# FFN, mixer and merge chunks as whole tiles of three 256-column products, with two buffers moved by 64 bytes

## What was changed

All chunks of `piece` go to `whole_piece`. The sums are then finished in PSUM: `low_copy` goes, and VectorE takes a pair of tiles with one operation instead of two or more. The token chunks (`v`, `av`) keep their pair form. `STAGGER` (ahead of `h_split`) goes from 1472 to 192 bytes, 64 bytes are put behind `act_split`, the region `C`, where `merged` lies, is moved to the same offset modulo 256 from `w_split` as `h_split`, and the early weights lie 64 bytes further in their homes. The core of the diff (the ScalarE and VectorE callers of the other stages are changed alike):

```diff
         raw = place("raw", [128, RAW_SLOTS, 2048])
+        w_split_at = top[0]
         w_split = place("w_split", [128, SPLIT_SLOTS, 2, 1024], f32r)
...
-        STAGGER = 1472
+        STAGGER = 192
         region(STAGGER)
         h_split = place("h_split", [128, KT, 2 * T], f32r)
         ACT_SPLIT = top[0]
         act_split = place("act_split", [128, KT, 2 * T], f32r)
+        region(64)
...
+        top[0] += (w_split_at + STAGGER - top[0]) % 256
         C = region(REGION)
...
-        early_at = (C + KT * T * 4, ACT_SPLIT + KT * T * 4)
+        early_at = (C + KT * T * 4 + 64, ACT_SPLIT + KT * T * 4 + 64)
...
 def narrow_chunk(n, q, bank, rhs, pieces=4, need=None, between=None, after=1):
...
-                    piece(n.plus(p), p, 4, (bank, bank + 1), rhs, pieces, need)
+                    whole_piece(n.plus(p), p, 4, (bank,), rhs, 4 * pieces - 1, need)
...
 def wide_chunk(n, q, bank, rhs, pieces=8, need=None, after=2, between=None):
...
-                    piece(n.plus(p), p, 2, range(bank, bank + 4), rhs, pieces, need)
+                    whole_piece(n.plus(p), p, 2, (bank, bank + 2), rhs, 2 * pieces - 1, need)
...
 def second_chunk(norm, n, q):
...
-                    piece(n.plus(p), p, 2, range(4, 8), h_split, 8)
+                    whole_piece(n.plus(p), p, 2, (4, 6), h_split, 15)
...
-            def low_copy(q, bank, last, tiles=2):
-
-                act.wait_ge(piece_used, last.value(USED_CREDIT + 1))
-                act.wait_ge(pair_combined, q.value(PAIR_CREDIT - 1))
-                nc.scalar.activation(low[:, q.slot(2), 0:tiles, :], ps[:, bank:bank + tiles, T:2 * T],
-                                     ACT.Copy).then_inc(low_ready, 1)
...
-            def combine(q, bank, out, tiles=2, by=None):
-
-                dve.wait_ge(low_ready, q.value(1))
-                ins = tt(out, ps[:, bank:bank + tiles, 0:T], low[:, q.slot(2), 0:tiles, :], ALU.add)
-                if by is not None:
-                    ins.then_inc(vector_step, steps.one())
-                    dve.wait_ge(vector_step, steps.all())
-                    ins = tt(out, out, bcast(by[:, :], tiles), ALU.mult)
-                ins.then_inc(pair_combined, 1)
...
+            def summed(last):
+
+                dve.wait_ge(piece_used, last.value(USED_CREDIT + 1))
+
+            def take_scaled(last, bank, out):
+
+                summed(last)
+                tt(out, tiles_of(bank), bcast(pre_scale[:, :]), ALU.mult).then_inc(pair_combined, 1)
```

More of the change, by code:

```diff
@@ L563, in build, with low_turn @@
         CHUNKS2 += [(kind, j) for j in range(4) for kind in ("aq", "ak", "av")]
+        BY_TOKEN = [c for c, (kind, _) in enumerate(CHUNKS2) if kind in ("v", "av")]
+        def low_turn(c):
+            return 0 if c is None else 1 + BY_TOKEN.index(c)
         block = ctx.enter_context(nc.Block())
@@ L675, in _ @@
         def _(pe):
[L676 to L695, removed]
             def whole_tile(hi, lo, cols, out, rhs, k, start, stop):
@@ L965, in _ @@
                             pe.wait_ge(pair_combined, PAIR_CREDIT + qdown1[g] + 2 * c - 2)
-                        piece(Step(down1[g] + m), p, 2, range(4 * c, 4 * c + 4), act_split, 6, need)
+                        whole_piece(Step(down1[g] + m), p, 2, (4 * c, 4 * c + 2), act_split, 11, need)
                     wide_chunk(Step(down1[g] + 12), Step(qdown1[g] + 4), 0, act_split, pieces=6)
@@ L1306, in _, with y_squares @@
                 first_mixer(n)
[L1308 to L1315, removed]
+            def y_squares(norm, q, q0, y):
+                square(norm, q, pair_combined, PAIR_CREDIT + q0 + q + 1, y[:, 2 * q:2 * q + 2, :])
                 if q < GAINED:
@@ L1352, in out_product @@
                     before(n)
-                    for c, r in out_ends(pieces, n):
-                        wide_end(Step(q0 + 2 * c), 4 * (c % 2), Step(n0 + out_lasts(pieces)[c]), r)
                     if norm is not None:
                         for c, r in out_ends(pieces, n - 1):
-                            y_squares(norm, 2 * c + r, y)
+                            y_squares(norm, 2 * c + r, q0, y)
             def last_chunk(norm, y, next_piece=None):
@@ L1364, in last_chunk @@
                         split(Step(next_piece + p))
-                summed = 8 * (len(GROUPS1) - 2 + (3 if norm == N_POSTF2 else 0)) + 7
-                square(norm, 6, y_summed, summed, y[:, 12:14, :])
-                square_last(norm, ((closing_added, POST[norm] // 2 + 1), (y_summed, summed + 1)),
+                before = POST[norm] // 2
+                square(norm, 6, y_summed, 2 * before + 1, y[:, 12:14, :])
+                square_last(norm, ((closing_added, before + 1), (y_summed, 2 * before + 2)),
                             (y[:, 14, :], y[:, 15, :]))
@@ L1392, in gate_end @@
             def gate_end(n0, q0, chunk, p):
-                if p in (3, 4):
-                    r = p - 3
-                    low_copy(q0.plus(r), 2 * r, n0.plus(7))
                 if p in (4, 5):
@@ L1408, in val_end @@
             def val_end(n0, q0, chunk, first, p):
-                if p in (3, 4):
-                    r = p - 3
-                    low_copy(q0.plus(2 + r), 4 + 2 * r, n0.plus(15))
                 if p in (4, 5):
@@ L1447, in up_chunks @@
                         gate_end(n0, q0, chunk, 7)
[L1449 to L1454, removed]
             first = 0
             for g, n in enumerate(GROUPS1):
[L1458 to L1461, removed]
+                up_chunks(g, first, None, lambda p: None, skip=0 if g else 8)
                 with act.Fori(1, n) as i:
@@ L1477, in gate_rows @@
                     act.wait_ge(pair_combined, qG2 + PAIR_CREDIT - 1)
-                    slot = Step(qG2).slot(2)
+                    slot = low_turn(None) % 2
                     for part, source in enumerate((ps[0:64, 4, T:2 * T], ps[64:128, 4, 0:T])):
@@ L1504, in chunk_end_2 @@
                 if o == 4 and kind in ("v", "av"):
-                    bank, last = 2 * ((c + 1) % 2), Step(last_of(piece2, c))
+                    bank, last, turn = 2 * ((c + 1) % 2), Step(last_of(piece2, c)), low_turn(c)
                     act.wait_ge(piece_used, last.value(USED_CREDIT + 1))
@@ L1509, in chunk_end_2 @@
                     for s in range(2):
-                        ins = nc.scalar.activation(low[:, q.slot(2), s, :], ps[:, bank + s, T:2 * T], ACT.Copy,
+                        ins = nc.scalar.activation(low[:, turn % 2, s, :], ps[:, bank + s, T:2 * T], ACT.Copy,
                                                    scale=pre_col[:, s:s + 1])
                     ins.then_inc(low_ready, 1)
-                elif o == 4 and c > 1:
-                    low_copy(q, 2 * ((c + 1) % 2), Step(last_of(piece2, c)))
                 elif o == 5 and kind in ("q", "k"):
@@ L1630, in merge_end @@
                 q = turn.times(8).plus(qY2 + c)
-                if o == 4:
-                    low_copy(q, 2 * ((c + 1) % 2), turn.times(24).plus(Y2 + MERGE_LAST[c]))
-                elif o == 5 and c < 4:
+                if o == 5 and c < 4:
                     gate = (gate_pair, squares)[c // 2][:, c % 2, :, :]
@@ L1666, in relu_end @@
                                          gate_conv[:, 2 * r:2 * r + 2, :], ACT.Copy).then_inc(unit_hi, 1)
-                if p in (3, 4) and not late:
-                    low_copy(Step(q + p - 3), 4 * (c % 2) + 2 * (p - 3), Step(n + 7))
             for g in range(4):
@@ L1681, in _ @@
                             relu_end(g, c - 1, p)
-                        elif g and p in (3, 4):
-                            wide_end(Step(qM2 + 16 * g - 2), 4, Step(M2 + 64 * g - 1), p - 3)
                 out_product(M2 + 64 * g + 32, qM2 + 16 * g + 8, 8, N_POSTF2 if g == 3 else None, y,
@@ L1774, in split, with combine_tokens @@
                 tt(lo, raw[:, slot, half:half + 1024], hi.bitcast(f32), ALU.subtract).then_inc(lo_ready, 1)
-            def combine(q, bank, out, tiles=2, by=None):
-                dve.wait_ge(low_ready, q.value(1))
-                ins = tt(out, ps[:, bank:bank + tiles, 0:T], low[:, q.slot(2), 0:tiles, :], ALU.add)
-                if by is not None:
-                    ins.then_inc(vector_step, steps.one())
-                    dve.wait_ge(vector_step, steps.all())
-                    ins = tt(out, out, bcast(by[:, :], tiles), ALU.mult)
-                ins.then_inc(pair_combined, 1)
-            def combine_tokens(q, bank, out):
-                dve.wait_ge(low_ready, q.value(1))
+            def summed(last):
[3 more added lines that the diff above has]
+                tt(out, tiles_of(bank), bcast(pre_scale[:, :]), ALU.mult).then_inc(pair_combined, 1)
+            def combine_tokens(c, bank, out):
+                turn = low_turn(c)
+                dve.wait_ge(low_ready, turn + 1)
                 dve.wait_ge(pre_col_loaded, 16)
                 for s in range(2):
-                    ins = stt(out[:, s, 0:T], ps[:, bank + s, 0:T], pre_col[:, s:s + 1], low[:, q.slot(2), s, :],
```

(72 more changed lines are left out.)

## The program it belongs to

```python
def first_block(x, ...):
    h = rms_norm(x, norm_mix_pre);  u = h @ w_in                  # 2048 x 4352
    y = concat([short_conv(u_a), conformer_conv(u_b), pool(u_c)]) @ w_out
    x = x + rms_norm(y, norm_mix_post)
    h = rms_norm(x, norm_ffn_pre)
    up = causal_depthwise_conv(h @ w_up, conv_w) + conv_b         # 2048 x 11264
    gate, val = split(up)
    x = x + rms_norm((silu(gate) * val) @ w_down, norm_ffn_post)  # 5632 x 2048
def second_block(x, ...):
    proj = rmsnorm(x, norm_mix_pre) @ w_in                        # 2048 x 11272
    # mLSTM (4 heads of 256) and block attention (8 heads of 128) on slices of proj
    merged = sigmoid(g_m) * (h_m @ w_branch_m) + sigmoid(g_a) * (h_a @ w_branch_a)
    x = x + rmsnorm(merged @ w_out, norm_mix_post)
    u = square(relu(rmsnorm(x, norm_ffn_pre) @ w_up))             # 2048 x 8192
    x = x + rmsnorm(u @ w_down, norm_ffn_post)                    # 8192 x 2048
```

## The kernel as it stood

| what | value |
|---|---|
| time, median of three | 2479.66 us |
| profiled execution's own time; its span | 2478.45 us; 2476.2 us |
| TensorE busy in matmuls | 2455.0 us (99%), 15394 matmuls |
| VectorE busy | 1744.4 us (70%) |
| ScalarE busy | 1277.6 us (52%) |
| mean granted TensorE clock | 0.998 |
| DMA | 459.10 MB, mean 185 GB/s |
| chain that ended last | TensorE 90%, VectorE 7%, ScalarE 1% |

### Profiler output for the unedited kernel

How to read it: one execution, slowest core, us unless ns; L and a number is a source line. 1 busy time by engine, 2 the same in 40 slices (tenths; PEclk the granted TensorE clock), 3 DMA queues, 4 the chain that set the end, 5 groups by cost and what they waited for, 6 DMA issues and landing times.

```text
span 2476.2 us, 38802 instructions
## 1 busy us (share of the span) xinstructions
PE 2455.0 (99%) x15394; PEld 2203.6 (89%) x15394; DVE 1744.4 (70%) x2277; ACT 1277.6 (52%) x1627; POOL 36.8 (1%) x35
## 2 busy tenths in 40 slices
PE   9999999999999999999999999999999999999999
PEld 9999988888888888888888888899988888888887
DVE  8998587865776578797777766664875665665665
ACT  6445655544554455666654445445544444444454
POOL 0000100000000000100000000001000000000001
PEclk9999999999999999999999999999999999999999
DMA  8565555555555555565655566655565655655652
GB/s 290 176 192 174 175 187 187 186 193 192 187 191 187 187 187 189 160 195 171 187 165 180 176 187 192 187 187 186 158 202 187 187 188 190 191 194 188 187 187 102
DMA packets 308052, 459.10 MB, mean 185 GB/s; under 512 B 14789, under 2 KB 156370, under 8 KB 307922
## 3 DMA queue, kind: packets, MB, share of 16 engines
q1 hardware_dynamic: 304112, 456.34, 56.9%
q10 hardware_dynamic: 3810, 0.94, 0.2%
HBM read 455.15 MB, written 2.11 MB: 185 GB/s over the span
## 4 chain that ended last, share of the span: by engine, by line
PE 90%; DVE 7%; ACT 1%; issue 1%; DMA 0%; SPq 0%; DVEq 0%; ACTq 0%
PE ps L693 26%; PE ps L691 22%; PE ps L694 13%; PE ps L690 11%; PE ps L699 3%; PE ps L701 3%; PE ps L700 3%; DVE w_split L1763 3%; DVE conv_b L1766 2%; PE ps L795 1%; PE ps L793 1%; PE ps L735 1%; PE ps L736 1%; PE ps L739 1%; PE ps L796 1%
## 5 line engine op out<-in xcount | busy, mean ns | idle before, releaser
L1763 DVE TENSOR_TENSOR w_split<-raw,w_split 128x1024 fp32r<-128x1024 f32 (+1 forms) x856 | 1045.0, 1224 | 683.1 <-ACT w_split L1135 680.9
L1135 ACT ACTIVATE w_split<-raw 128x1024 fp32r<-128x1024 f32 x853 | 900.3, 1058 | 983.8 <-PE ps L691 798.1
L693 PE MATMUL ps<-h_split,w_split 128*128 128x512 f32 x1802 | 710.3, 399 | 0.2
L691 PE MATMUL ps<-h_split,w_split 128*128 128x512 f32 x1590 | 617.6, 388 | 0.0
L694 PE MATMUL ps<-h_split,w_split 128*128 128x256 f32 x1802 | 506.5, 281 | 0.0
L690 PE MATMUL ps<-h_split,w_split 128*128 128x256 f32 x1590 | 439.4, 276 | 0.0
L693 PE MATMUL ps<-act_split,w_split 128*128 128x512 f32 x1004 | 393.2, 398 | 0.5 <-DVE scaled L1763 0.3
L694 PEld LDWEIGHTS ps<-h_split,w_split 128*128 128x128 f32 x1802 | 338.8, 188 | 59.0
L690 PEld LDWEIGHTS ps<-h_split,w_split 128*128 128x128 f32 x1590 | 298.9, 188 | 75.7
L693 PEld LDWEIGHTS ps<-h_split,w_split 128*128 128x128 f32 x1802 | 338.4, 188 | 10.6 <-DVE w_split L1763 0.8
L691 PE MATMUL ps<-act_split,w_split 128*128 128x512 f32 x868 | 337.1, 388 | 0.0
(11 more groups left out here) (301 smaller groups left out, 2956.1 us busy)
## 6 DMA issues: line engine op xcount, KB each, us to landing
raw<-w_up SPq DMA_DIRECT2D x152, 1024.0 KB, 5.1
raw<-w_in SPq DMA_DIRECT2D x114, 1024.0 KB, 5.3
raw<-w_down SPq DMA_DIRECT2D x108, 1024.0 KB, 5.0
raw<-w_out SPq DMA_DIRECT2D x32, 1024.0 KB, 5.0
raw<-w_in SPq DMA_DIRECT2D x16, 512.0 KB, 5.0
raw<-w_branch_m SPq DMA_DIRECT2D x8, 1024.0 KB, 5.7
raw<-w_branch_a SPq DMA_DIRECT2D x8, 1024.0 KB, 5.6
outT<-x SPq DMA_DIRECT2D x7, 256.0 KB, 2.1
```

Source lines behind the costliest of these rows:

```text
L691: last = nc.tensor.matmul(wide, hi[:, cols], rhs[:, k, :], start=False, stop=end)
L693: nc.tensor.matmul(wide, hi[:, cols], rhs[:, k, :], start=first, stop=False)
L1135: nc.scalar.activation(split_home(n)[0], raw[:, slot, half:half + 1024], ACT.Copy).then_inc(hi_ready, 1)
L1763: return nc.vector.tensor_tensor(out, a, b, op)
```

## Timing with the edit

Run time went down by 0.98%.

The changed kernel took 2455.64 us, the median of four executions (2448.36 to 2457.98), against 2479.51 us of the kernel before: a ratio of 0.9902, with a 95% interval of 0.989 to 0.9914. Run again beside the later experiments it took 2468.86 us (six executions, 2443.12 to 2478.9) against 2478.43 us: 0.9939, 0.9898 to 0.998. It is faster, by 10 to 24 us, and it spreads over 36 us where the kernel before stays within 7. The ratios leave out executions more than 1.5% above a kernel's fastest (four of ten in the first experiment, two of five in the fifth, at the same granted clock as the others), while medians and ranges are of all executions.

The account below looks back on a forecast made before the run. TensorE, busy 99% of the span, was taken to bound the kernel; 20 us gained on `h_split`, 15 us lost on `act_split` and a few us from `merged` and boundaries gave 2479.7 - 12, about 2468 us, 8 times in 10 between 2440 and 2500.

Parts of the forecast that it names:

- TensorE's pace per tile decides: Changed chunks, 5,264 tiles: TensorE's time per weight tile counts, 0.346 us as a pair against 0.340 to 0.356 whole.
- the freed engines give little: Work taken off ScalarE and VectorE, busy 52% and 70%: a few us at stage boundaries at most.
- `h_split` keeps the fast pace and `act_split` the slow one: Likeliest case for the changed tiles: 3,392 on `h_split` gain 20 us, 1,872 on `act_split` lose 15 us.
- a fast tile gains 0.006 us: Changed tiles: 0.340 us whole against 0.346 us as a pair; 32 us if all 5,264 were fast.
- the 2448 us put down for that case: Every changed tile at 0.340 us: 32 us would go, to 2448 us or a little less.
- wide pieces (four tiles across two banks) might be what is slow: Rival: 3,920 wide tiles lose 31 us, 1,344 narrow ones gain 8 us, 2502 us; slower overall given 0.26.
- the moved buffers bring relief: Moved buffers give some relief from the slow pace: a few us from `merged` and from the boundaries.
- The 4 us foreseen for it: The 256 tiles that read `merged` would gain 4 us at the fast pace.

Follow-up runs that it names:

- the first experiment: The kernel before with each tile of a changed chunk cut into three products, still one tile to a bank, copies, combines and addresses unchanged: 2490.02 us, ratio 0.9993.
- the fifth: The changed kernel with its address moves undone, all chunks still in whole form: 2469.76 us, median of five executions, ratio 0.9904.

## Looking back

### Why the prediction missed

**The main cause.** A weight tile as three products of 256 columns has two paces on TensorE, 0.340 and 0.353 us, on either side of the 0.347 us of a pair (one product of 512 columns and one of 256). The changed kernel is faster because most of its products run in the fast pace: in the profiled execution 3,407 of 19,200 are slow. All fast, the 5,264 changed tiles give back 5,264 x 0.0072 = 38 us; the slow products cost 15.1 us, of which the kernel before already paid 7.5 us in the tiles that it had in three products. That is 38 + 7.5 - 15.1 = 30 us, against 29.9 us between the profiled executions. When another execution of the same instructions had 10,070 slow products, its span was 30.8 us longer, and the gain was gone (2478.9 us).

**That TensorE's pace per tile decides, and the freed engines give little: right.** TensorE is busy 99% before and after. With the tiles cut in three and every copy, combine and address left as before, the time already reached 2458.23 us at its quickest and 2506.43 us at its slowest; less what the slow products lost its profiled span comes to 2431.8 us, against 2431.2 and 2432.3 us of two executions of the changed kernel. So about 1 us at most is left for the freed engines, the shared banks and the moves together.

**That `h_split` keeps the fast pace and `act_split` the slow one: this step failed.** The prediction took 20 us of gain on 3,392 tiles less 15 us of loss on 1,872, because in the trace of before tiles on `act_split` and `merged` in the two `w_out` products were slow and tiles on `h_split` in the first mixer fast. But that was the pace of stretches, not of places. The trace of before already has the other pace on the same buffer, the same line and the same product `w_out`, in windows 229.5 to 240 us and 246 to 290 us:

```profile
L699 PE MATMUL ps<-act_split,w_split 128*128 128x256 f32 x31 | 8.6, 276 | 0.0
...
L699 PE MATMUL ps<-act_split,w_split 128*128 128x256 f32 x126 | 35.4, 281 | 0.0
```

In the second FFN after the change both `act_split` and `h_split` ran at 276 ns a product in one execution and at 281 ns in another, with the same code and addresses. The loss of 15 us on `act_split` did not come; the forecast gain of 12 us was half of the 24 us measured.

**That a fast tile gains 0.006 us: too small.** The pair's 0.346 us was read in the middle of a chunk, where the order of its two products alternates from tile to tile. At the head of each chunk four tiles in a row begin with the wide product and take 0.353 us; over 1,902 tiles in a row it is 0.3472, against 0.3400 in the fast pace, so the gain is 0.0072 us a tile. So with every tile fast 38 us go and not 32, and one execution at 2443.12 us lies below the 2448 us put down for that case.

**How much was luck.** Which stretches run slow differs from execution to execution. Six later executions of the changed kernel had a median of 2468.86 us, next to the 2468 us forecast: that is luck, for the one of them that was profiled has both buffers at both paces.

**That wide pieces (four tiles across two banks) might be what is slow: wrong as a cause.** The 1,920 wide tiles of the second FFN ran wholly fast or wholly slow. The price was also too high: slow, the stage took 731.7 us against 719.9 us before and 705.2 us fast, so a slow tile loses 6 ns against a pair and not 8. (The sum put down for this case, 2479.7 + 31 - 8, is 2503 us and not 2502.)

**That the moved buffers bring relief: not shown for the time.** The kernel before with the moved addresses alone took 2480.4 us against 2478.78 us without them, with `merged` still at 281 ns a product. The 4 us foreseen for it came in the changed kernel (that stage went from 95.2 to 91.3 us), where the fast stretch that begins at 1412 us runs on through it.

The Trainium skill, in TensorE: Matmul & The Clock Gate, section Back-to-back issue gap, gives isolated gaps of 262 cycles for 256 columns and 518 for 512. An estimate from that page makes a pair 780 cycles and three products 786, 2.5 ns a tile dearer, or 13 us more in all. The trace has the pair at 347 ns and the three products at 340 or 353 ns, and the measurement decides. The Trainium skill, in SBUF — State Buffer, section Who interferes with whom, gives TensorE two independent read ports, for the moving operand and for weights. Read so that the moves should not matter, the moves alone agree with it (ratio 1.0007), while the long stretch that was fast only with them leaves the question open.

### What to carry to other kernels

Before a pace measured in one stretch is carried to another, ask whether it belongs to the operands or to that stretch: look for the same instruction at another duration elsewhere in the trace at hand (here `act_split` at 276 and 281 ns in one product), and in a second execution. Where a form of product has two paces, more executions are needed than for a steady one, and adding up what the slow products lose (here 4.4 ns each) explains the spread before any theory about buffers does. When the bottleneck engine is 99% busy, the start-to-start time of its products is the term to get right, over a whole stretch and not over a few tiles.

### What the runs showed of the hardware

- A stream of loads and products of 256 columns ran at 113 or 118 ns a product at a granted clock of 1.00, uniformly over hundreds of microseconds: 5,783 products in a row at 113.3 ns in one execution of the changed kernel, 5,879 at 117.8 ns in the other. The pairs of 512 and 256 columns showed one pace, 0.3472 us a tile, with 0.353 us where four tiles in a row begin with the wide product.
- The pace is kept until the stream halts or another product comes between. A wait can turn it or leave it: in the changed kernel a wait of 0.43 us for weights, with no other product in between, turned it from fast to slow at 347 us; with the tiles cut and all else as before, a wait of 0.44 us at 345 us left it fast. One product of 128 columns put in ahead of each chunk turned it chunk after chunk; two in a row did not. That fits a dependence on an even or odd place in the row of products, though not of each tile: a tile has three products, so neighbouring tiles begin at an even and an odd place, and they run at one pace. The width of the extra product was not varied, so a dependence on the shift in time is not excluded. What in the chip causes it is open.
- Whether a wait turns it is not fixed, and so the same kernel took 2443.12 to 2478.9 us.
- `merged` at its old place had a third, uneven pace: 281, 284 and 285 ns for its three products in the changed kernel without the moved addresses, 281 ns for all at the new place in the kernel before with the moves alone. By the starts it is 0.356 us a tile in the kernel before against 0.353 there, that is less than 1 us over 256 tiles.
- The moved addresses seem to bear on the choice: the stretch from 34 to 102 us was slow in five of five traces with them and fast in three of three without, and the one from some 1416 us through `w_out`, where the tiles were cut in three, fast in four of four with them and slow in two of two without. The first of these reads `h_split`, whose offset modulo 256 from the weights the moves keep (1472 and 192 bytes differ by five times 256). Why it is so was not tried.
